# Norms inside dense stages: eight tiles of squares summed on VectorE, then one ones product on TensorE

**Profiler page.** One profiled execution on the slowest core, in us unless ns is written; L12 is line 12 of the kernel. 1 busy time (PEld: TensorE's weight loads), 2 busy tenths in 40 slices (PEclk: granted clock), 3 DMA queues, 4 the chain that ended last, 5 costly groups with the idle time before them and its releaser, 6 DMA issues.

```text
span 4009.6 us, 62974 instructions
## 1 busy us (share of the span) xinstructions
PE 3748.8 (93%) x23922; PEld 3193.2 (80%) x23922; DVE 2341.3 (58%) x3627; ACT 1764.5 (44%) x2602; POOL 67.1 (2%) x32
## 2 busy tenths in 40 slices
PE   8999899999999999999687999999899999999998
PEld 7977679999997678999575999995787877676655
DVE  7565545755645564665436466532455554688887
ACT  5522244444642234344224344434344444577776
POOL 0000020000000011000000000000000000000000
PEclk9999999999999999999898999999899999999999
DMA  5421445454441344555220455541255555699996
GB/s 204 145 98 53 157 132 174 155 185 157 160 143 54 113 149 137 167 183 184 71 68 1 162 181 176 182 130 51 83 185 173 184 173 184 205 331 338 337 341 254
DMA packets 181883, 657.67 MB, mean 164 GB/s; under 512 B 20208, under 2 KB 22256, under 8 KB 181056
## 3 DMA queue, kind: packets, MB, share of 16 engines
q1 hardware_dynamic: 180576, 648.39, 47.7%
q0 software_dynamic: 1120, 6.67, 0.5%
HBM read 653.92 MB, written 1.05 MB: 163 GB/s over the span
## 4 chain that ended last, share of the span: by engine, by line
PE 85%; DVE 10%; ACT 3%; issue 2%; DMA 0%; ACTq 0%; DVEq 0%; POOL 0%; SPq 0%
PE bank L765 14%; PE bank L767 13%; PE bank L766 13%; PE bank L1126 5%; PE bank L1128 5%; PE bank L1127 5%; PE bank L1647 4%; PE bank L383 3%; PE bank L1150 3%; PE bank L1152 3%; PE bank L1151 3%; PE bank L590 1%; PE bank L348 1%; DVE moe_w_low L1249 1%; PE bank L611 1%
## 5 line engine op out<-in xcount | busy, mean ns | idle before, releaser
L1249 DVE TENSOR_TENSOR moe_w_low<-ring,moe_w_high 128x1024 fp32r<-128x1024 f32 x528 | 639.9, 1224 | 261.5 <-ACT moe_w_high L1189 252.8
L1189 ACT ACTIVATE moe_w_high<-ring 128x1024 fp32r<-128x1024 f32 x528 | 555.9, 1060 | 327.4 <-PE bank L1128 215.7
L802 DVE TENSOR_TENSOR gates_w_low<-ring,gates_w_high 128x1024 fp32r<-128x1024 f32 x244 | 319.1, 1314 | 236.3 <-ACT gates_w_high L787 236.1
L1126 PE MATMUL bank<-moe_w_high,picked_high 128*128 128x512 f32 (+4 forms) x968 | 389.9, 403 | 27.1 <-DVE moe_w_low L1249 27.1
L1128 PE MATMUL bank<-moe_w_high,picked_low 128*128 128x512 f32 (+4 forms) x968 | 382.7, 395 | 0.0
L1127 PE MATMUL bank<-moe_w_low,picked_high 128*128 128x512 f32 (+4 forms) x968 | 382.1, 395 | 0.0
L787 ACT ACTIVATE gates_w_high<-ring 128x1024 fp32r<-128x1024 f32 x244 | 256.5, 1055 | 250.7 <-PE bank L767 250.7
L765 PE MATMUL bank<-first_x_high,first_w_high 128*128 128x256 f32 x848 | 244.8, 289 | 1.3 <-DVE first_w_low L802 1.1
L767 PE MATMUL bank<-first_x_low,first_w_high 128*128 128x256 f32 x848 | 242.3, 286 | 0.0
L766 PE MATMUL bank<-first_x_high,first_w_low 128*128 128x256 f32 x848 | 242.3, 286 | 0.0
L1126 PEld LDWEIGHTS bank<-moe_w_high,picked_high 128*128 128x128 f32 (+4 forms) x968 | 164.6, 170 | 90.3 <-DVE moe_w_low L1249 32.7
(11 more groups left out here) (480 smaller groups left out, 9521.3 us busy)
## 6 DMA issues: line engine op xcount, KB each, us to landing
ring<-in_moe SPq DMA_DIRECT2D x528, 512.0 KB, 4.9
ring<-in_w_in SPq DMA_DIRECT2D x186, 512.0 KB, 3.3
ring<-in_w_ffn SPq DMA_DIRECT2D x132, 512.0 KB, 3.3
ring<-in_even_ffn SPq DMA_DIRECT2D x132, 512.0 KB, 3.3
ring<-in_mod_w SPq DMA_DIRECT2D x96, 512.0 KB, 3.3
ring<-in_w_branch SPq DMA_DIRECT2D x48, 512.0 KB, 3.3
ring<-in_w_mem SPq DMA_DIRECT2D x32, 512.0 KB, 3.4
ring<-in_even_in SPq DMA_DIRECT2D x20, 512.0 KB, 3.3
```

Of the source, the lines that this page charges most:

```text
L802: subtract(low[:, s % 3, :], ring[:, g % RING, :], high[:, s % 3, :], ALU.subtract)\
L1126: mm(out, xh, wh, start=i == 0, stop=False)
L1189: nc.scalar.activation(high[:, (s0 + q) % 3, :], ring[:, (g0 + q) % RING, :], ACT.Copy).then_inc(c.sem("high_ready"), 1)
L1249: tt(low[:, (s0 + q) % 3, :], ring[:, (g0 + q) % RING, :], high[:, (s0 + q) % 3, :], ALU.subtract)\
```

**Starting point.**

- time, median of 3 runs: 4020.31 us (4015.95 to 4021.83)
- profiled execution: 4011.43 us, its span 4009.6 us
- TensorE (PE) busy: 3748.8 us, 93%
- VectorE (DVE) busy: 2341.3 us, 58%
- ScalarE (ACT) busy: 1764.5 us, 44%
- chain that ended last: PE 85%, DVE 10%, ACT 3%, issue 2%
- ones product of a mean (L496): x176, 379 ns each (median)
- reciprocal of a root (L508): x14, 1753 ns each (median)

**Task.**

```python
def rmsnorm(x, g):
    xf = x.astype(jnp.float32)
    y = xf * lax.rsqrt(jnp.mean(xf * xf, axis=-1, keepdims=True) + NORM_EPS)
    return (y * g.astype(jnp.float32)).astype(x.dtype)

def first_block(...):
    for l in range(DEPTH):                       # DEPTH = 2
        h = rmsnorm(x, norm_mix[l])              # norm "mix", then h @ w_in[l]
        ...
        x = x + merged @ w_out[l]
        h = rmsnorm(x, norm_ffn[l])              # norm "ffn"
        gt, up = jnp.split(h @ w_ffn_in[l], 2, axis=-1)
        x = x + (jax.nn.silu(gt) * up) @ w_ffn_out[l]
    return rmsnorm(x, norm_final)
```

**Change tried.** For eight norms (mix and ffn of both layers, e2 and o1 of both sides) VectorE now adds the eight tiles of squares into one 128x256 tile (`fold`), and TensorE makes one ones product of it (`folded_mean`). The sums are written to the tile that later holds the root. In the mix stage, the ones product also moves from behind the second slab to behind the third, and the root on ScalarE from behind the copy of slab 4 to behind that of slab 5. In the two even feed-forward stages the ones product and what follows it move back by one period (three slabs). The other norms (mem, final, e1, cq, ckv) stay.

```diff
+def fold(ve, tag, squares, sums):
+    ve.eng.wait_ge(*ve.c.at("squared", tag))
+    ve.c.nc.vector.tensor_reduce(sums, squares.rearrange("p k t -> p t k"), AXX, ALU.add).then_inc(*ve.count("folded", tag))
+
+def folded_mean(te, k, tag, sums, bank):
+    te.eng.wait_ge(*te.c.at("folded", tag))
+    te.eng.wait_ge(*te.take(tag, bank=bank))
+    te.c.nc.tensor.matmul(te.bank[:, 0:T], k["ones"], sums, start=True, stop=True).then_inc(*te.filled(tag))
...
                 dn_slabs(0, 2, x=raw_x, ready=lambda kk: c.at("raw_split", (("mix", l), kk)))
-                mean_tensor(te, k, ("mix", l), sq8, KT, T, 6)
-                dn_slabs(2, RAW, x=raw_x)
+                dn_slabs(2, 3, x=raw_x)
+                folded_mean(te, k, ("mix", l), root_mix, 6)
+                dn_slabs(3, RAW, x=raw_x)
...
-                           lambda: mean_tensor(te, k, ("ffn", l), sq8, KT, T, 6))
+                           lambda: folded_mean(te, k, ("ffn", l), root_mix, 6))
...
-            mean_tensor(te, k, ("e2", 0), sq8, KT, T, 6)
+            folded_mean(te, k, ("e2", 0), root_mix, 6)
...
-                    if f == 2:
-                        mean_tensor(te, k, side, sq8, KT, T, 6)
+                    if f == 3:
+                        folded_mean(te, k, side, sums, 6)
...
-            mean_tensor(te, k, ("o1", 1), sq8, KT, T, 6)
+            folded_mean(te, k, ("o1", 1), root_mem, 6)
...
                     high(i + 3)
-                    if i == 1:
+                    if i == 2:
                         mean_scalar(sc, ("mix", l), root_mix, KT)
...
                 for q in range(3, DN + SA):
                     low(q)
+                    if q == 3:
+                        fold(ve, ("mix", l), sq8, root_mix)
                     if q == 4:
                         mean_vector(ve, ("mix", l), root_mix)
...
+                fold(ve, ("ffn", l), sq8, root_mix)
...
+            fold(ve, ("e2", 0), sq8, root_mix)
             added("even_out1", 0, 2, 0, 1)
             mean_vector(ve, ("e2", 0), root_mix)
...
             def ffn_hook(f):
-                if f == 3:
+                if f == 2:
+                    fold(ve, ("e2", 1), sq8, root_mem)
+                if f == 4:
                     mean_vector(ve, ("e2", 1), root_mem)
-                if f == 4:
+                if f == 5:
...
+            fold(ve, ("o1", 1), sq8, root_mem)
             mean_vector(ve, ("o1", 1), root_mem)
```

More of the change, by code:

```diff
@@ L1918, in _ @@
             gemm_tiles(te, stream, "even_out1", ring, lambda i: Z[:, i, T:T2], 0, 1)
-            mean_tensor(te, k, ("e2", 0), sq8, KT, T, 6)
+            folded_mean(te, k, ("e2", 0), root_mix, 6)
             gemm_tiles(te, stream, "even_out1", ring, lambda i: Z[:, i, T:T2], 1, KT)
-            for n, side in enumerate((("e2", 1), ("o1", 0))):
+            for n, (side, sums) in enumerate(((("e2", 1), root_mem), (("o1", 0), root_mix))):
                 pe.wait_ge(*c.at("shift_split", (("e2", n), KT - 1)))
                 def hook(f):
-                    if f == 2:
-                        mean_tensor(te, k, side, sq8, KT, T, 6)
+                    if f == 3:
+                        folded_mean(te, k, side, sums, 6)
                 ffn_tensor(te, stream, f"even_ffn{n}", ("even", n), ffn_w, ffn_x[n], hidden, FT, hook=hook)
@@ L2274, in ffn_hook @@
                     square_pairs(sc, ("e2", 1), side(1), sq8, lambda i: c.empty(("even_out1", 0, i)))
-                if f == 3:
+                if f == 4:
                     mean_scalar(sc, ("e2", 1), root_mem, KT)
-                if f == 5:
+                if f == 6:
                     shifted_tiles(sc, ("e2", 1), hn, shift(0, 3, 1), ffn_x[1][0])
@@ L2838, in ffn_hook @@
             def ffn_hook(f):
-                if f == 3:
+                if f == 2:
+                    fold(ve, ("e2", 1), sq8, root_mem)
+                if f == 4:
                     mean_vector(ve, ("e2", 1), root_mem)
-                if f == 4:
+                if f == 5:
                     dve.wait_ge(*c.at("rooted", ("e2", 1)))
                     scaled_tiles(ve, ("e2", 1), side(1), gains[:, 3, :], root_mem, hn)
-                if f == 6:
+                if f == 7:
                     shifted_low(ve, ("e2", 1), hn, mod(0, 3, 1), ffn_x[1][0], ffn_x[1][1])
@@ L2854, in ffn_hook @@
             def ffn_hook(f):
-                if f == 3:
+                if f == 2:
+                    fold(ve, ("o1", 0), sq8, root_mix)
+                if f == 4:
                     mean_vector(ve, ("o1", 0), root_mix)
-                if f == 4:
+                if f == 5:
                     dve.wait_ge(*c.at("rooted", ("o1", 0)))
```

**Forecast.** The prediction took TensorE, busy back to back, to bound the kernel where the change acts. Its terms 15 + 2.5 + 1.8 summed to 19.3 us, shaded to 17.8, giving 4002.5 us, range 3996 to 4013.

**After the run.** The kernel needs nearly the same time, 0.29% less.

The changed kernel took 4008.07 us (median of 16 runs, 4002.64 to 4013.1), the kernel before 4021.09 us (16 runs, 4010.15 to 4023.93): ratio 0.9971, 95% interval 0.9964 to 0.9979. In a second comparison it was 4007.94 us (10 runs) against 4016.39 us (19 runs), ratio 0.9976, interval 0.9966 to 0.9985. So it is faster, by 8 to 13 us. The two profiled executions differ by 3 us only (4011.43 and 4008.23 us): the one of before ran at a mean granted clock of 0.969, the one of after at 0.966, and single executions of a kernel differ by up to 14 us, the longer ones at the lower clock. The stages are therefore compared one by one.

The account below looks back on a forecast made before the run.

Parts of the forecast that it names:

- 3.0 us for each norm where VectorE has time to spare: At ffn twice, e2 side 1 and both o1, the fold fits idle time: about 3.0 us each, 15 us together.
- The two ffn norms at 3.0 us each: In the feed-forward stages the fold fits VectorE's idle time and ends before TensorE reaches the product: about 3.0 us per norm.
- The fold at 2.2 to 2.5 us: On VectorE, folding 2048 elements per partition takes 2.2 to 2.5 us, estimated from a 128x1024 operation of 1.23 us.
- e2 side 0 at 2.5 us: At e2 side 0 the fold ends near 2233.7, TensorE arrives at 2233.4: a stall of some 0.4 us leaves 2.5 us.
- The mix norms at 0.9 us each: In the mix stages the later root delays slab 5's low part, TensorE stalls some 3.7 us: net about 0.9 us each.
- the stall of 1 us forecast at slab 6: In the mix stage, TensorE's 2.7 us stall at slab 6, waiting for ScalarE's copy, shrinks to about 1 us.
- The strongest way to slower, a fold of twice the length: At all eight places a fold of 4.5 to 5 us holds up low parts: about 4030 us; slower given 0.05.

**Why the prediction was right in its range and wrong in two terms.**

The kernel became faster because TensorE makes one ones product where it made eight, at places where TensorE is the engine that sets the pace: at o1 side 1 the next product starts 0.43 us after the ones product's start, where it was 3.45 us. Eight such places could give 24 us; between the same instructions the traces show 12.1, and some of that went with a lower clock. The forecast added the norms up to 19.3 us and took off 1.5 without naming a reason. The time, 4008.07 us, lies in the forecast range of 3996 to 4013 us, above the forecast 4002.5; the range took in gains from 7 to 24 us, so that the number held though two terms of the sum failed is owed to the width of the range.

- **3.0 us for each norm where VectorE has time to spare: held at three places.** e2 side 1 and o1 side 0 gave 5.4 us together, o1 side 1 3.0 us. With the fold at these three alone the trace showed the same sum, 8.5 us; at equal clock, by a straight line through all runs, the time was 8.2 us under before. With a fold of 2.3 us in three additions the first two gave 6.0 us together.
- **The two ffn norms at 3.0 us each: wrong, they gave 0.6 and 0.7 us.** The step that failed is that the fold fits into VectorE's idle time there. VectorE did idle 4.2 us ahead of the reciprocal, but 2.5 us of that went away as the root came that much earlier, and the fold needs 3.8 us; the clearing of four banks (2.1 us) and a low part (1.2 us) stand in VectorE's queue between the two. In layer 0 the reciprocal started 2.0 us after its root was there, and TensorE waited for the low part of the hidden tile that it multiplies next, 6.1 us in both layers together where it had been 2.1. With the fold in three additions of 2.4 us from start to end, the product behind the last such wait came 1.4 to 1.5 us earlier in each layer, and with a reduction over neighbouring elements, 2.28 us, 1.5 to 1.6 us earlier, which shows the cause. Even so it came 2.0 to 2.3 us earlier than before the change, not 3.0: TensorE isn't busy back to back there, as the forecast had it, but waited before the change too, 1.9 us for a weight slab's low part and 1.1 us for a hidden tile in each stage. In the run with three additions 3.4 us at the lower clock behind that wait then took the gain back.
- **The fold at 2.2 to 2.5 us: mis-sized, it takes 3.81 us.** It was scaled from an operation on neighbouring elements. With the same count of elements and sums but neighbours it takes 2.28 us, so the step of 1 KB between the elements that are read one after the other is what was missed.
- **e2 side 0 at 2.5 us: 1.3 us,** the same mis-sized fold. TensorE idles 1.47 us for it; with the fold in three additions 0.23 us, and the stretch is 1.2 us shorter: a gain of 2.5 us, as forecast.
- **The mix norms at 0.9 us each: the mechanism held, the size was 0.5 and 0.6 us.** The root stands behind ScalarE's copy of slab 5, which waits for slab 2, and behind a table load, and the low part of slab 5 comes late. TensorE waited 3.1 to 3.3 us there, where 3.7 was forecast, and the stall of 1 us forecast at slab 6 stayed out, as slab 5 ran partly at the lower clock and took longer than that stall would have. With the root put ahead of that copy the stretch was 1.7 and 1.9 us shorter.
- **The strongest way to slower, a fold of twice the length, came halfway.** It is 1.6 times the estimate. It cost gains at three norms, but at none of the eight norms did the stage around it become slower.
- **Not in the forecast at all: the clock.** In the stage that dispatches the tokens to the experts, which the change doesn't touch, the same products took 65.3 us at a granted clock of 0.84 before, and 69.7 us at 0.76 in the changed kernel. With the fold at e2 side 1 and both o1 norms alone it was 70.1 us at 0.76, with it at the five others alone 65.0 us at 0.87. Of the six traces with the fold at those three places, five have 0.76; the sixth, a single execution with the fold over neighbours, has 65.0 us at 0.87. Over repeated runs the mean clock was 0.9655 to 0.9669 with the three places, 0.9677 and 0.9693 without. So the loss goes with the three places in five traces of six; why the clock stands low for longer there was not settled. Behind that stage the first traced execution of the changed kernel lost another 5.2 us, 1121.6 us at 0.98 for the products that took 1116.3 us at 0.99 before; a second one took 1116.4 us, so this part is not the kernel's.

**What to carry to other kernels.**

Moving work from the engine that sets the pace to an idle one gives what was moved only where the result isn't needed soon: count what stands in the queue of the receiving engine between the new work and the next thing that the pacing engine waits for, not its idle share. Price a reduction by how far apart the elements lie that it reads one after the other; adding halves of a tile reads neighbours, and was 1.4 us shorter here than the reduction. When a change is worth a few tenths of a per cent, compare stages between the same instructions, as the clock alone moves the whole by as much (here 2.6 us for 0.001 of mean clock).

**What the runs showed of the hardware.**

- A reduction on VectorE over 2048 float32 elements to 256 sums took 3.65 to 3.90 us with elements 1 KB apart and 2.28 us with neighbours; three additions of halves took 1.22 + 0.69 + 0.42 us.
- In the mix and ffn stages TensorE's clock stood at 1.2 GHz for stretches of 3.4 us, at times 6.8 us, mostly in or just behind a wait. In the mix stages of both layers it fell within the wait ahead of slab 5 or up to 1.5 us behind it in all five traces in which this wait was 3 to 4 us long, and not there in the one in which it was 1.8 us. The length of the wait alone doesn't settle it: behind the wait of 2.7 us ahead of slab 6 in the kernel before it fell in layer 1 and not in layer 0, and in the ffn stages it fell behind a wait of 1.95 us. Such a stretch of 3.4 us cost next to nothing where TensorE had another wait ahead of it, and some 1.5 us more where products ran back to back (ffn stages, fold by reduction against fold in three additions).
- Stages that became some 8 us shorter went, in five traces of six, with a clock of 0.76 in place of 0.84 in a stage some 170 us later whose instructions are the same; in the sixth trace it was 0.87. The cause is open.
